# Banded attention by pairs of heads: weights normed on Pool, values resident in the matmul array, output split in place of the queries

## The edit

`WindowHeads` becomes `WindowPairs`: a unit is a pair of heads on one query tile, so there are 16. The six score matmuls of a pair alternate between the heads, whose queries and keys lie in partitions 0 to 63 and 64 to 127, and go to two adjacent PSUM banks, which mask and maximum then take in one instruction each. Pool multiplies the exponentials by the reciprocal of their sum before they are turned. In the value matmuls the values are the loaded operand, doubled over both partition halves of the output, and the turned weights of both heads move, 256 columns at a time. The output comes out turned; ACT and DVE split it straight into the buffers that held the queries, and the stage `yt` is gone. The values are split twice, once for each half (`DoubleValues`), and their halves and those of the weights get other buffers. PSUM becomes one tensor of eight banks, and the scratch for dynamic DMA is set to 4096.

```diff
-class WindowHeads(Heads):
-
-
-    halved = True
...
-    def mix(self, s, u):
-        g = self.units[u][0] // GROUP
-        out, n = self.k.ps(self.mixes[u][0])[:, 0:2 * HEAD_DIM], HEAD_DIM
-        hi, lo = self.m["at_hi"][:, u % 2, :], self.m["at_lo"][:, u % 2, :]
-        blocks = [self.v[:, source, :, b, g * n:(g + 1) * n] for source in range(2) for b in range(NT)]
-        for b, v in enumerate(blocks):
-            s.e.matmul(out.rearrange("p (w n) -> p w n", w=2), hi[:, b * P:b * P + P], v, start=(b == 0), stop=False)
-            last = s.e.matmul(out[:, 0:n], lo[:, b * P:b * P + P], v[:, 0, :], start=False, stop=(b == 3))
-        return last
...
+class WindowPairs(Stage):
...
+        self.units = [(j, t) for j in range(N_HEADS // 2) for t in range(NT)]
+        self.n = len(self.units)
+
+    def half(self, jj):
+        pairs = [2 * j + t for j in (2 * jj, 2 * jj + 1) for t in range(NT)]
+        return [(self.name, what, p) for p in pairs for what in ("out_hi", "out_lo")]
+
+    def plan(self, s):
+        self.scores, self.turns, self.mixes = {}, {}, {}
+        for i in range(-2, self.n + 1):
+            if i + 2 < self.n:
+                self.scores[i + 2] = [self.k.take_bank(2 * (i % 2) + c) for c in range(2)]
+            if 0 <= i < self.n:
+                self.turns[i] = [self.k.take_bank(4 + c) for c in range(2)]
+            if 0 <= i - 1 < self.n:
+                self.mixes[i - 1] = self.k.take_bank(6 + i % 2)
+        yield
+
+    def soft(self, p, c):
+        return self.m["work"][:, 2 * (p % 2) + c, :]
+
+    def pe(self, s):
         s.wait_ge(*self.ready)
+        for i in range(-2, self.n + 1):
+            if i + 2 < self.n:
+                self.score(s, i + 2)
+            if 0 <= i < self.n:
+                for c in range(2):
+                    use = self.turns[i][c]
+                    s.wait_ge((self.name, "scaled", i, c), self.k.empty(use))
+                    for b in range(4):
+                        cols = slice(b * P, b * P + P)
+                        last = s.e.transpose(self.k.ps(use[0])[:, cols], self.soft(i, c)[:, cols], self.m["ident"][:])
+                    s.then_inc(last, "pe_attn", (self.name, "turned", i, c))
+            if 0 <= i - 1 < self.n:
+                self.mix(s, i - 1)
+        s.mark((self.name, "pe"))
+        yield
+
+    def score(self, s, p):
+        j, t = self.units[p]
+        for use in self.scores[p]:
+            s.wait_ge(self.k.empty(use))
         for i, (x, w) in enumerate(((0, 0), (0, 1), (1, 0))):
+            for c, use in enumerate(self.scores[p]):
+                rows = slice(c * HEAD_DIM, (c + 1) * HEAD_DIM)
+                last = s.e.matmul(self.k.ps(use[0]).rearrange("p (c s) -> p c s", c=2),
+                                  self.q[x][rows, j, t * P:t * P + P], self.keys[rows, :, w, 2 * j // GROUP, :],
+                                  start=(i == 0), stop=(i == 2))
+        s.then_inc(last, "pe_attn", (self.name, "scored", p))
+
+    def mix(self, s, p):
+        j, t = self.units[p]
+        g, use = 2 * j // GROUP, self.mixes[p]
+        hi, lo = self.m["at_hi"][:, p % 2], self.m["at_lo"][:, p % 2]
+        s.wait_ge((self.name, "lo", p, 1), self.k.empty(use))
+        for b in range(4):
+            vh, vl = [v[:, b // 2, b % 2, g, :, :] for v in self.v]
+            for i, (v, a) in enumerate(((vh, hi), (vl, hi), (vh, lo))):
+                last = s.e.matmul(self.k.ps(use[0])[:, 0:2 * P], v, a[:, b, :, :], start=(b == 0 and i == 0),
+                                  stop=(b == 3 and i == 2))
+        s.then_inc(last, "pe_attn", (self.name, "mixed", p))
+
+    def act(self, s):
+        for i in range(-2, self.n + 1):
+            if 0 <= i + 1 < self.n:
+                self.exponents(s, i + 1)
+            if 0 <= i < self.n:
+                for c, use in enumerate(self.turns[i]):
+                    s.wait_ge((self.name, "turned", i, c), (self.name, "mixed", i - 2), *self.free)
+                    s.then_inc(s.e.activation(self.m["at_hi"][:, i % 2, :, c, :],
+                                              self.k.ps(use[0]).rearrange("p (b q) -> p b q", b=4), ACT.Copy),
+                               "act_out", (self.name, "hi", i, c))
+            if 0 <= i - 1 < self.n:
+                j, t = self.units[i - 1]
+                s.wait_ge((self.name, "mixed", i - 1))
+                for c in range(2):
+                    rows = slice(c * HEAD_DIM, (c + 1) * HEAD_DIM)
+                    s.then_inc(s.e.activation(self.dst[0][rows, j, t * P:t * P + P],
+                                              self.k.ps(self.mixes[i - 1][0])[rows, c * P:c * P + P], ACT.Copy),
+                               "act_out", (self.name, "out_hi", i - 1))
+        s.mark((self.name, "act"))
+        yield
+
+    def exponents(self, s, p):
+        st = self.m["st"][:, p % 4, :]
+        s.wait_ge((self.name, "bias", p), *self.free)
+        for c, use in enumerate(self.scores[p]):
+            s.wait_ge((self.name, "turned", p - 2, c))
+            s.then_inc(s.e.activation(self.soft(p, c), self.k.ps(use[0]), ACT.Exp, bias=st[:, 2 + c:3 + c],
+                                      accum_out=st[:, 6 + c:7 + c]), "act_out", ("bank", *use))
+        s.then_inc(s.e.activation(st[:, 8:10], st[:, 4:6], ACT.Exp), "act_out", (self.name, "exp", p))
+
+    def dve(self, s):
+        for i in range(-2, self.n + 1):
+            if i + 2 < self.n:
+                self.soften(s, i + 2)
+            if 0 <= i + 1 < self.n:
+                st = self.m["st"][:, (i + 1) % 4, :]
+                s.wait_ge((self.name, "exp", i + 1))
+                s.then_inc(s.e.tensor_tensor(st[:, 10:12], st[:, 6:8], st[:, 8:10], ALU.add), "dve_out")
+                s.wait_prev()
+                s.then_inc(s.e.reciprocal(st[:, 12:14], st[:, 10:12]), "dve_out", (self.name, "scale", i + 1))
+            if 0 <= i < self.n:
+                for c, use in enumerate(self.turns[i]):
+                    hi = self.m["at_hi"][:, i % 2, :, c, :]
+                    s.wait_ge((self.name, "hi", i, c), (self.name, "mixed", i - 2), *self.free)
+                    s.then_inc(s.e.tensor_tensor(self.m["at_lo"][:, i % 2, :, c, :],
+                                                 self.k.ps(use[0]).rearrange("p (b q) -> p b q", b=4),
+                                                 hi.bitcast(F32), ALU.subtract), "dve_out",
+                               (self.name, "lo", i, c), ("bank", *use))
+            if 0 <= i - 1 < self.n:
+                (j, t), use = self.units[i - 1], self.mixes[i - 1]
+                s.wait_ge((self.name, "out_hi", i - 1))
+                for c in range(2):
+                    rows, tok = slice(c * HEAD_DIM, (c + 1) * HEAD_DIM), slice(t * P, t * P + P)
+                    s.then_inc(s.e.tensor_tensor(self.dst[1][rows, j, tok], self.k.ps(use[0])[rows, c * P:c * P + P],
+                                                 self.dst[0][rows, j, tok].bitcast(F32), ALU.subtract), "dve_out",
+                               (self.name, "out_lo", i - 1), ("bank", *use))
+        s.mark((self.name, "dve"))
+        yield
+
+    def soften(self, s, p):
+        j, t = self.units[p]
+        st, first = self.m["st"][:, p % 4, :], self.scores[p][0][0]
+        other, sinks = slice(P, 2 * P) if t == 0 else slice(0, P), self.m["sinks"]
+        both = self.m["banks"][:, first:first + 2, :]
+        s.wait_ge((self.name, "scored", p), ("ld", "tables"))
+        s.then_inc(s.e.tensor_tensor(both[:, :, other], both[:, :, other],
+                                     self.m["window"][:, t, :].unsqueeze(1).to_broadcast([P, 2, P]), ALU.add), "dve_out")
         s.wait_prev()
+        s.wait_ge((self.name, "scaled", p - 4, 1), *self.free)
+        s.then_inc(s.e.tensor_reduce(st[:, 0:2], both, AX.X, ALU.max, negate=True), "dve_out")
         s.wait_prev()
         s.wait_ge("sinks")
+        s.then_inc(s.e.tensor_tensor(st[:, 2:4], st[:, 0:2], sinks[:, 1, 2 * j:2 * j + 2], ALU.min), "dve_out")
         s.wait_prev()
+        s.then_inc(s.e.tensor_tensor(st[:, 4:6], sinks[:, 0, 2 * j:2 * j + 2], st[:, 2:4], ALU.add), "dve_out",
+                   (self.name, "bias", p))
+
+    def pool(self, s):
+        for p in range(self.n):
+            st = self.m["st"][:, p % 4, :]
+            s.wait_ge((self.name, "scale", p))
+            for c in range(2):
+                s.then_inc(s.e.tensor_scalar(self.soft(p, c), self.soft(p, c), st[:, 12 + c:13 + c], None, ALU.mult),
+                           "pool_out", (self.name, "scaled", p, c))
+        yield
...
+class DoubleValues(Stage):
+
+
+    def __init__(self, k, name, src, dst, ready, free):
+        super().__init__(k, name)
+        self.src = src.rearrange("p t (g n) -> p t g n", g=N_KV)
+        self.dst, self.ready, self.free = dst, ready, free
+
+    def act(self, s):
+        for c in range(2):
+            s.wait_ge(*self.ready, *self.free)
```

(74 more changed lines are left out.)

## What the kernel has to compute

```python
def window_sink_attention(h, hc, w_qkv, b_qkv, w_o, sink, cos, sin, ctx_queries):
    q, k, v = jnp.split(h @ w_qkv + b_qkv, [Q_WIDTH, Q_WIDTH + KV_WIDTH], axis=-1)
    ...
    def block(bi):
        ...
        s_win = jnp.einsum('bqhgd,bkhd->bhgqk', q_b, k_b, preferred_element_type=jnp.float32)
        s_win = jnp.where(valid, s_win, NEG_INF)
        s_ctx = jnp.einsum('bqhgd,bkhd->bhgqk', q_b, kc, preferred_element_type=jnp.float32)
        sinks = jnp.broadcast_to(sink_logit, s_ctx.shape[:-1] + (1,))
        p = jax.nn.softmax(jnp.concatenate([s_win, s_ctx, sinks], axis=-1), axis=-1).astype(v.dtype)
        o = (jnp.einsum('bhgqk,bkhd->bqhgd', p[..., :SPAN], v_b)
             + jnp.einsum('bhgqk,bkhd->bqhgd', p[..., SPAN:SPAN + C_], vc))
        return o
    ...
    y = o @ w_o
```

## Baseline

| | before |
|---|---|
| device time, median of 3 | 2395.13 us |
| time of the profiled execution | 2396.4 us |
| its span | 2393.1 us |
| matmuls (PE), busy | 2241.9 us, 94% |
| weight loads (PEld), busy | 1862.8 us, 78% |
| DVE, busy | 1559.8 us, 65% |
| ACT, busy | 1005.6 us, 42% |
| POOL, busy | 43.4 us, 2% |
| mean granted PE clock | 0.938 |

### Its profile

One profiled execution on the slowest core, in us unless ns is written; L12 is line 12 of the kernel. 1 busy time (PEld: TensorE's weight loads), 2 busy tenths in 40 slices (PEclk: granted clock), 3 DMA queues, 4 the chain that ended last, 5 costly groups with the idle time before them and its releaser, 6 DMA issues.

```text
span 2393.1 us, 26176 instructions
## 1 busy us (share of the span) xinstructions
PE 2241.9 (94%) x10494; PEld 1862.8 (78%) x10494; DVE 1559.8 (65%) x1995; ACT 1005.6 (42%) x1205; POOL 43.4 (2%) x86
## 2 busy tenths in 40 slices
PE   6999899889999999999998998799899989978997
PEld 6988688677878888887887887578788778867885
DVE  3455756678888777657776767755667665466444
ACT  4444544443343344344344334444444444434442
POOL 0000001000000000000000000000000000000000
PEclk9999799989999999999999999855799999989998
DMA  7364254557776777757785874400287655534551
GB/s 271 122 212 172 79 176 153 184 175 239 257 251 231 254 260 266 246 163 239 267 264 174 274 254 147 172 1 1 91 287 256 229 163 189 184 106 141 193 187 42
DMA packets 295767, 452.97 MB, mean 189 GB/s; under 512 B 12608, under 2 KB 191040, under 8 KB 295648
## 3 DMA queue, kind: packets, MB, share of 16 engines
q1 hardware_dynamic: 289360, 434.68, 54.0%
q0 software_dynamic: 5600, 14.48, 2.0%
q10 hardware_dynamic: 688, 2.16, 0.2%
HBM read 450.22 MB, written 1.05 MB: 189 GB/s over the span
## 4 chain that ended last, share of the span: by engine, by line
PE 76%; DVE 13%; ACT 4%; DMA 4%; issue 2%; SPq 0%; ACTq 0%; DVEq 0%
PE bank L1613 33%; PE bank L1640 16%; PE bank L412 12%; PE bank L468 5%; DMA b<-in_mod_w 4%; DVE lo L254 3%; PE bank L731 2%; DVE b L1450 2%; PE bank L1624 1%; PE bank L531 1%; ACT hi L245 1%; PE bank L771 1%; PE bank L322 1%; DVE bn L1028 1%; PE bank L772 1%
## 5 line engine op out<-in xcount | busy, mean ns | idle before, releaser
L254 DVE TENSOR_TENSOR lo<-raw,hi 128x2048 fp32r<-128x2048 f32 x342 | 779.2, 2285 | 370.6 <-ACT hi L245 367.7
L245 ACT ACTIVATE hi<-raw 128x2048 fp32r<-128x2048 f32 x342 | 651.0, 1909 | 367.6 <-PE bank L1640 251.4
L1613 PE MATMUL bank<-hi,xt_hi 128*128 128x512 f32 x1392 | 558.1, 401 | 10.4 <-DVE xt_lo L374 7.6
L1613 PE MATMUL bank<-hi,xt_lo 128*128 128x512 f32 x1392 | 547.6, 393 | 0.0
L1613 PE MATMUL bank<-lo,xt_hi 128*128 128x512 f32 x1392 | 547.1, 393 | 0.0
L1613 PEld LDWEIGHTS bank<-hi,xt_hi 128*128 128x128 f32 x1392 | 265.0, 190 | 65.1 <-issue 10.0
L1613 PEld LDWEIGHTS bank<-hi,xt_lo 128*128 128x128 f32 x1392 | 264.3, 190 | 57.4
L1613 PEld LDWEIGHTS bank<-lo,xt_hi 128*128 128x128 f32 x1392 | 265.2, 191 | 53.4 <-issue 0.5
L1640 PE MATMUL bank<-hi,ht_hi 128*128 128x512 f32 x696 | 222.6, 395 | 6.8 <-DVE ht_lo L1691 6.8
L1640 PE MATMUL bank<-lo,ht_hi 128*128 128x512 f32 x696 | 219.8, 392 | 0.0
L1640 PE MATMUL bank<-hi,ht_lo 128*128 128x512 f32 x696 | 219.2, 391 | 0.0
(11 more groups left out here) (291 smaller groups left out, 2579.5 us busy)
## 6 DMA issues: line engine op xcount, KB each, us to landing
raw<-in_ffn_wi SPq DMA_DIRECT2D x220, 512.0 KB, 4.9
b<-in_mod_w SPq DMA_DIRECT2D x144, 512.0 KB, 5.9
raw<-in_w SPq DMA_DIRECT2D x128, 512.0 KB, 4.5
raw<-in_ffn_wo SPq DMA_DIRECT2D x55, 1024.0 KB, 4.9
raw<-in_w_in SPq DMA_DIRECT2D x40, 1024.0 KB, 5.3
raw<-in_w SPq DMA_DIRECT2D x32, 1024.0 KB, 5.0
raw<-in_w_branch SPq DMA_DIRECT2D x12, 1024.0 KB, 5.1
raw<-in_w_mem_kv SPq DMA_DIRECT2D x8, 1024.0 KB, 7.5
```

Of the source, the lines that this page charges most:

```text
L245: s.then_inc(s.e.activation(self.m["hi"][:, n % SPLIT_SLOTS, 0:used], self.m["raw"][:, n % RAW_SLOTS, 0:used], ACT.Copy), "act_hi", ("hi", n))
L254: s.then_inc(s.e.tensor_tensor(self.m["lo"][:, n % SPLIT_SLOTS, 0:used], self.m["raw"][:, n % RAW_SLOTS, 0:used], self.m["hi"][:, n % SPLI ...
L1613: last = s.e.matmul(ps[:], a[:, kk, tok], b[:, j, :], start=(kk == 0 and p == 0), stop=(kk == KD - 1 and p == 2))
```

## Expected

The prediction took the matmul engine at half clock as the attention stage's bound. Its terms, 133 - 99 - 4 - 1.5 + 3.8, gave 32 us saved and a forecast of 2366 us, between 2342 and 2385.

## Timing with the edit

Run time went down by 2.5%.

With the change the kernel takes 2333.55 us, the median of four runs (2331.17 to 2338.05), beside 2394.95 us before: a ratio of 0.9746, 95% interval 0.9729 to 0.9764. That is 61 us faster. The profiled execution, the slowest of the four, took 2338.05 us; its span is 2336.3 us.

What follows compares the result with a forecast made beforehand.

Steps and rivals of the forecast that it cites:

- the sum: Whole kernel: 133 - 99 - 4 - 1.5 + 3.8 = 32 us gained, with sixteen pairs at 6.2 us.
- what bounds the old stage: Attention stage before: bound by the matmul engine at half clock, 1.2 GHz, busy for 30.00 of 30 us.
- the price of a pair at half clock: Attention, two heads on one query tile: 8.3 us before, 5.9 to 6.3 after, or 7.1 to 7.5 without side by side.
- a gain of about 13 us without it: Score matmuls: if row halves do not run side by side, six take 2.6 to 3.1 us, not 1.5; gain about 13.
- a case worth 50 us: Attention stage: if the wider matmuls bring the full clock back, the gain could be 50 us; no chance given.
- the vector engine keeping its 4.8 us of work for two heads: Attention: vector engine has 4.8 us of work for two units before and keeps about that per pair.
- Pool's multiply: Attention, each pair: Pool's two multiplies, an estimate of 1 us each, fit beneath the other work.
- The removed turning of the output: Behind the attention: turning goes, 1681.68 to about 1686.5, 4.8 us less 1 for the last split, 3.8 gained.
- The doubled split of the values: Ahead of the attention: splitting the values twice adds 1.5 us.
- The feared other side: Pool's multiply above 4.4 us makes Pool the limit, 9 us a pair, kernel near 2408 us; slower had chance 0.04.

## Review

### Why the prediction was right in direction and wrong in size

The prediction was 2366 us, between 2342 and 2385; measured were 2333.55 us. A gain of 32 us was forecast by the sum, and 61 came.

**The main cause of the gain.** Before, the attention stage was limited by the matmul engine at 1.2 GHz, and 138.0 us passed from its first score matmul to the first matmul of the projection behind it. Two parts of the change made that 78.9 us: the scores of two heads run side by side on the two row halves of the array, and the value matmuls move 256 columns at a time. They act in two ways: they take work from the engine at 1.2 GHz, and together they bring it to 2.4 GHz and keep it there. With both undone in the changed kernel it took 2395.0 us, the time of before. With only the scores kept apart it took 2354.3 us, with only the value matmuls in the old form 2353.7 us. So either alone gives 41 us and both give 61. They don't add up: either alone already has the full clock for a part of the stretch, and with both the matmul engine is no longer the limit. It is then busy for 8 of 10 us, the vector engine for 8.8, and the chain that ended last runs through the vector engine and Pool.

**Right: what bounds the old stage, and the price of a pair at half clock.** The prediction took a pair of heads from 8.3 to 6.2 us at 1.2 GHz: 1.6 less for the scores if the halves run side by side, 0.7 less for the values. With both undone a pair took 8.49 us; putting the scores side by side made it 6.73, 1.76 less, and wide value matmuls alone made it 7.80, 0.69 less. An estimate with both, worked out from these, is 8.49 - 1.76 - 0.69 = 6.04 us. For the side by side, the Trainium skill, "TensorEngine Tiling (Array Packing)", section "Key Properties", says that different tiles of the array can load and multiply in parallel. This case's trace agrees: six score matmuls take 1.58 us at 1.2 GHz, as three of one head did before. The prediction left this open, with a gain of about 13 us without it; at the start of the old stage, where the scores of four units follow each other, twelve of them were through in 3.85 us, or 0.32 each in place of 0.43, so the profile of before already showed it.

**Wrong: the sum was taken at 1.2 GHz to its end.** This is the step that failed: sixteen pairs at 6.2 us each, 99 us, with the clock held at half speed. The prediction named a return of the full clock only as a case worth 50 us, outside the sum and outside the likeliest case. In fact the granted clock rose to 1.00 in the first value matmuls, near 1566.7 us, and stayed for the rest of the stage. A pair took 4.48 us in place of the 6.04 of the estimate, which is 16 x 1.56 = 25 us, and that is most of the missing 29. The rest is in the smaller terms below and in scatter outside the stretch. Even the case of 50 us was too small, because it rests on the vector engine keeping its 4.8 us of work for two heads; by its busy share after the change (8.83 of 10 us, 4.48 us a pair) it has 4.0. A price of the clock was measured directly, too: two kernels with the same sixteen value matmuls a pair, moving 128 and 64 columns in one and 256 in the other, took 2353.7 us with a clock that went up and down and 2337.1 us with one that stayed up.

The sign that could have been read in the profile of before is the granted clock of 0.50 in a stretch where the matmul engine is busy for 30.00 of 30 us. The clock was not kept low by pauses there; it stayed low in unbroken work of a certain kind. A change of that kind of work puts the clock itself in play. The old kernel with a burst of 48 wide matmuls ahead of the stage shows the other side: it entered at clock 1.00, fell to 0.50 in the first ten microseconds, in steps with pauses, stayed there, and took 2393.4 us, as before. The Trainium skill, "TensorE: Matmul & The Clock Gate", section "What's actually happening", puts it that the array is throttled by default and activity releases it. The trace agrees in part: behind a pause of 8.33 us the eight transposes of the keys took 1.97 us before the change, and 1.03 right behind the burst. But busy time alone did not release it: the old stage was busy for 10.00 of 10 us at 0.50.

**Mis-sized, small.** Pool's multiply was set at 1 us, an estimate with no row behind it, beneath the work of the matmul engine. It takes 1.56 us, two of them are 3.1 us of a loop of 8.97 us for two pairs, and with the multiply left out the stretch fell from 78.9 to 69.5 us. It did not undo the gain, but at full clock it sets the pace together with the vector engine. The removed turning of the output was set at 3.8 us net; from the start of the last value matmul to the projection there were 5.8 us before and 0.1 after. The doubled split of the values was set at 1.5 us; from the transposes of the keys to the first score matmul there were 4.3 us before and 5.1 after, 0.8 more.

**The feared other side.** That Pool could be the limit with more than 4.4 us a multiply did not come: 1.56 us, so it is busy for about 7 of 10 us.

**What stays open.** By what the chip judges the work was not sought. The runs show that either the wide value matmuls or the side by side scores alone raise the clock for a time only, that neither leaves it at 0.50 throughout, and that both keep it up; and that widening the movement alone turned the clock that went up and down into one that stayed. Whether the old kernel, reordered so that its stage starts without thin steps, would keep a clock of 1.00 was not tried.

### What to carry to other kernels

Read the granted clock of the stage before pricing a change in it. If it is 0.50 while the matmul engine is busy without a pause, compute the sum at both clocks and give the second a real chance, above all if the change makes matmuls wider or lets two run at once; if it is read as given, close to half of the gain can be missed, as here. At the higher clock look for the next limit, here a loop through Pool and the vector engine, because gains of two changes that both relieve the matmul engine stop adding there.

### What was not expected of the hardware

- A matmul engine that is busy for 100.00 of 100 us can stay at 1.2 GHz (the kernel before, 1560 to 1660 us, clock 0.50), and one that is busy for 8 of 10 us can hold 2.4 GHz (the changed kernel, from 1570 us on, clock 1.00).
- The two row halves run side by side even if the matmuls of one half are issued as three in a row and those of the other behind them: 1.42 us for six at 1.2 GHz in either order. Four transposes over all 128 rows between the heads end it: then three matmuls take 1.58 us by themselves.
- Pool takes 1.56 us to multiply 128x512 fp32 values by a column. The vector engine does the same instruction on the same shape in 0.48 us elsewhere in this kernel (L1525), and its passes with two operands over 128x512 in the attention take 0.68. The Trainium skill, "GPSIMD Engine Reference", section "Engine selection", calls one-input operations on Pool roughly line-rate; the measurement here differs, with 3.2 times the vector engine's time.
